# Trunk layer on eight cores: first weights issued beside x, last row pairs interleaved, code projection moved

### What does this kernel compute?

```python
def swiglu(h, w1, w3, w2):
    return (jax.nn.silu(h @ w1) * (h @ w3)) @ w2
...
        x = x + 0.5 * swiglu(rmsnorm(x, ffn1_norm[l]), ffn1_w1[l], ffn1_w3[l], ffn1_w2[l])
        x = x + hybrid_mixer(rmsnorm(x, mix_norm[l]), w_in[l], w_alpha[l], b_alpha[l], gla_head_norm[l],
                             w_up_a[l], pool_mix[l], pool_scale[l], w_up_b[l], w_mix_out[l])
        x = x + cross_attention(rmsnorm(x, xa_norm[l]), rmsnorm(mem, mem_norm[l]),
                                xa_wq[l], xa_wk[l], xa_wv[l], xa_wo[l])
        x = x + 0.5 * swiglu(rmsnorm(x, ffn2_norm[l]), ffn2_w1[l], ffn2_w3[l], ffn2_w2[l])
    return rmsnorm(x, final_norm)
```

### What was edited?

The first weights are issued without a wait, the second when x's first chunk has landed instead of behind the first weights; mem is issued when x's second chunk has landed. 64 more small matmuls follow the first sum of squares. Where the last row pair had the order FIRST_CHUNK_EARLY, now the last two have it, and they are interleaved: five products of pair 2, five of pair 3, then the last two of each. The sum of squares of pair 2 is taken chunk by chunk. The code projection of both chunks stands ahead of k's second chunk.

```diff
-DOWN_BANKS = [(6, 7, 2, 3, 5), (0, 1, 4, 5, 7)]
+DOWN_BANKS = [(6, 7, 2, 3, 6), (0, 1, 4, 5, 7)]
...
 def down_plan(t, layer, i):
 
-    if i < 3:
-        return STEADY
-    return SUMS_EARLY if layer == 1 and t + 1 < NT else FIRST_CHUNK_EARLY
+    if layer == 1 and t + 1 < NT:
+        return SUMS_EARLY if i == 3 else STEADY
+    return FIRST_CHUNK_EARLY if i >= 2 else STEADY
+
+
+def down_steps(t, layer):
+
+    steps = [(i, pos) for i in range(4) for pos in range(7)]
+    if down_plan(t, layer, 3) is FIRST_CHUNK_EARLY:
+        steps[14:] = [(i, pos) for part in (range(5), range(5, 7)) for i in (2, 3) for pos in part]
+    return steps
...
         def first_loads():
-            pool.wait_ge(S["xin00"], at("xin00", 0))
             load(("w13", 0, 0, 0), w13_d[0][0], ("up", 0, 0, 1, 1, 3), i=0)
-            pool.wait_ge(S["slot0"], at("slot0", "w13", 0, 0, 0))
+            pool.wait_ge(S["xin01"], at("xin01", 0))
             load(("w13", 0, 0, 1), w13_d[0][1], ("up", 0, 0, 3, 1, 3), i=1)
...
         load_chunk(1)
+        sp.wait_ge(S["xin11"], at("xin11", 1))
         sp.dma_start(out=memT[:], in_=mem_d).then_inc(S["mem"], tick16("mem"))
...
-                pe.wait_ge(S["sqsum"], at("sqsum", kind, t, 2))
+                pe.wait_ge(S["sqsum"], at("sqsum", kind, t, 2, c))
...
-            for i in range(4):
-                for n, bank, fresh, _ in down_plan(t, l, i):
+            for i, pos in down_steps(t, l):
+                for n, bank, fresh, _ in down_plan(t, l, i)[pos:pos + 1]:
...
-                    if i == 3 and n == 5 and down_plan(t, l, 3) is FIRST_CHUNK_EARLY:
+                    if i == 2 and n == 5 and down_plan(t, l, 3) is FIRST_CHUNK_EARLY:
                         ones("mix" if l == 0 else "fin", t, 0, NORM_BANK)
...
+                if s == 1:
+                    code(t)
                 for m in range(4):
                     proj(("k", t, m, s), ("k", t, m, s), wk_, m, 8, hT, s)
-            wc = v3(weights("code", t), 8, 32)
-            for s in range(2):
-                b = ring()
-                group(("code", t, s), b, ("code", t, s),
-                      [(banks[b][32 * (kc % 4):32 * (kc % 4) + 32, :], wc[:, kc, :], hT[:, kc, sl(s)], kc < 4, kc >= 4)
-                       for kc in range(8)], adds=True)
...
         ones("f1", 0, 0)
+        for i in range(64):
+            pe.matmul(banks[7][:, 0:128], onesD[:], onesV[:], start=True, stop=True)
...
-                if t == 0 and l == 0 and s == 0 and j == 1:
+                if t == 0 and l == 0 and s == 1 and j == 0:
                     squares("mem", 0, 0)
...
+            places = [(i, c) for i in range(4) for c in range(2)]
+            if down_plan(t, l, 3) is FIRST_CHUNK_EARLY:
+                places[4:] = [(2, 0), (3, 0), (2, 1), (3, 1)]
+            for i, c in places:
...
+        def chunk_summed(kind, t, c):
+            dve.wait_ge(S["sq"], at("sq", kind, t, c, 2))
+            dve.tensor_tensor(out=sqraw[:, c, 0, :], in0=sqraw[:, c, 0, :], in1=sqraw[:, c, 1, :], op=ALU.add).then_inc(
+                S["half"], tick("half", kind, t, 2, c))
+            dve.wait_ge(S["half"], at("half", kind, t, 2, c))
+            dve.tensor_tensor(out=sqacc[:, c], in0=sqacc[:, c], in1=sqraw[:, c, 0, :], op=ALU.add).then_inc(
+                S["sqsum"], tick("sqsum", kind, t, 2, c))
...
-                    if i > 0 and pos == 1:
+                    if i in (1, 2) and pos == 1:
                         down_summed(kind, t, i - 1)
+                    if i == 3 and pos == 1:
+                        chunk_summed(kind, t, 0)
+                    if i == 3 and pos == (5 if down_plan(t, l, 3) is FIRST_CHUNK_EARLY else 1):
+                        chunk_summed(kind, t, 1)
```

More of the change, by code:

```diff
@@ L871, in mem_work, with code @@
                               [(banks[b], pmx[:, g, :], wb[:, g, hf * 512:(hf + 1) * 512], True, True)])
+        def code(t):
+            wc = v3(weights("code", t), 8, 32)
+            for s in range(2):
+                b = ring()
+                group(("code", t, s), b, ("code", t, s),
+                      [(banks[b][32 * (kc % 4):32 * (kc % 4) + 32, :], wc[:, kc, :], hT[:, kc, sl(s)], kc < 4, kc >= 4)
+                       for kc in range(8)], adds=True)
         def mixer(t):
@@ L1120, in down_squares @@
                 act.wait_ge(S["mm"], at("mm", "ones", *before[0]))
+            elif i == 3:
+                act.wait_ge(S["sqsum"], at("sqsum", kind, t, 2, c))
             else:
@@ L1207, in ffn @@
             kind = "mix" if l == 0 else "fin"
-            for i in range(4):
-                if i == 3 and down_plan(t, l, 3) is FIRST_CHUNK_EARLY:
+            places = [(i, c) for i in range(4) for c in range(2)]
+            if down_plan(t, l, 3) is FIRST_CHUNK_EARLY:
+                places[4:] = [(2, 0), (3, 0), (2, 1), (3, 1)]
+            for i, c in places:
+                if (i, c) == (3, 0) and down_plan(t, l, 3) is FIRST_CHUNK_EARLY:
                     act.wait_ge(S["rstd"], at("rstd", *last_rest[0]))
@@ L1212, in ffn @@
                     act.wait_ge(S["ln"], at("ln", kind, t, "table"))
[L1213 to L1216, removed]
+                down_squares(kind, t, l, i, c)
+                if (i, c) == (3, 0) and down_plan(t, l, 3) is FIRST_CHUNK_EARLY:
+                    rest(kind, t, 0)
             before[0] = (kind, t, 1)
@@ L1595, in down @@
             former = {}
-            for i in range(4):
-                for pos, (n, bank, fresh, blocks) in enumerate(down_plan(t, l, i)):
+            for i, pos in down_steps(t, l):
+                for n, bank, fresh, blocks in down_plan(t, l, i)[pos:pos + 1]:
                     if i == 0:
@@ L1711, in mixer, with code_out @@
             kgT, smk, ogT, dfT, t1 = kgT2[t % 2], smk2[t % 2], ogT2[t % 2], dfT2[t % 2], t12[t % 2]
+            def code_out():
+                for s in range(2):
+                    key = ("code", t, s)
+                    dve.wait_ge(S["mm"], at("mm", *key))
+                    dve.tensor_scalar(out=aT[:, sl(s)], in0=banks[BANK.get(key, 0)], scalar1=small[:, O_ROW:O_ROW + 1],
+                                      scalar2=None, op0=ALU.add).then_inc(S["code"], tick("code", t, s))
             if t > 0:
@@ L1717, in mixer @@
                     scaled("mix", t, 1)
+                else:
+                    code_out()
                 for m in range(4):
@@ L1721, in mixer @@
                     dve.tensor_copy(out=kT[:, m, sl(s)], in_=banks[BANK.get(key, 0)]).then_inc(S["k"], tick("k", t, m, s))
[L1722 to L1726, removed]
             def fill(items):
```

### What did one profiled run look like?

One profiled execution on the slowest core, in us unless ns is written; L12 is line 12 of the kernel. 1 busy time (PEld: TensorE's weight loads), 2 busy tenths in 40 slices (PEclk: granted clock), 3 DMA queues, 4 the chain that ended last, 5 costly groups with the idle time before them and its releaser, 6 DMA issues.

```text
span 3016.9 us, 44757 instructions; the slowest of 8 cores (2989.3 to 3016.9 us)
## 1 busy us (share of the span) xinstructions
PE 2959.5 (98%) x14630; PEld 1384.3 (46%) x14630; DVE 1906.8 (63%) x2705; ACT 1132.7 (38%) x1608; POOL 184.6 (6%) x299
## 2 busy tenths in 40 slices
PE   7999999999999999999999999999999999999997
PEld 3544454444444455444444445444444444544443
DVE  3126477667687447667758646766757754676674
ACT  3121353454134145245324235435423414524431
POOL 1000000100000000010000000010000000001000
PEclk8889999999999999999999999999999999999999
DMA  9579542524874544424445453343445453522343
GB/s 182 93 140 210 110 80 47 150 46 83 203 158 120 120 68 80 120 57 74 131 121 117 149 99 71 57 126 56 84 149 124 115 134 60 95 70 57 69 115 119
DMA packets 47561, 321.19 MB, mean 106 GB/s; under 512 B 5808, under 2 KB 6512, under 8 KB 12144
## 3 DMA queue, kind: packets, MB, share of 16 engines
q0 software_dynamic: 37696, 258.23, 42.7%
q1 hardware_dynamic: 9648, 60.10, 5.5%
HBM read 452.79 MB, written 42.21 MB: 164 GB/s over the span
## 4 chain that ended last, share of the span: by engine, by line
PE 94%; DVE 3%; DMA 2%; issue 1%; ACT 0%; DVEq 0%; SPq 0%; ACTq 0%; POOLq 0%
PE psum_all L662 92%; DMA sb_sloth<-ffn_w 1%; PE psum_all L717 1%; PE psum_all L675 1%; DVE sb_hT L1437 0%; DVE sb_xbuf L1440 0%; DMA sb_xbuf<-x 0%; DVE sb_hT L1440 0%; DVE ov_ga_hi L1878 0%; DVE ov_pwA L1846 0%; DVE ov_pwB L1851 0%; DVE ov_dfT L1855 0%; DVE ov_t L1874 0%; DVE ov_nmx L1896 0%; DVE sb_xbuf L1608 0%
## 5 line engine op out<-in xcount | busy, mean ns | idle before, releaser
L662 PE MATMUL psum_all<-sb_hT,sb_sloth 128*128 128x512 f16 x6368 | 1442.5, 384 | 12.5 <-DMA sb_sloth<-ffn_w 12.2
L662 PEld LDWEIGHTS psum_all<-sb_hT,sb_sloth 128*128 128x128 f16 x6368 | 621.9, 99 | 765.4 <-issue 94.3
L662 PE MATMUL psum_all<-ov_T,sb_sloth 128*128 128x512 f16 x1512 | 346.9, 379 | 0.2
L662 PE MATMUL psum_all<-ov_gated,sb_sloth 128*128 128x512 f16 x1408 | 315.1, 379 | 0.0
L1608 DVE SCALAR_TENSOR_TENSOR sb_xbuf<-psum_all,sb_xbuf 128x512 f32<-128x512 f32 x237 | 161.8, 689 | 236.8 <-PE psum_all L662 236.3
L1123 ACT ACTIVATE ov_sqraw<-sb_xbuf 128x1024 bf16<-128x1024 f32 x64 | 65.0, 1051 | 469.4 <-DVE sb_xbuf L1608 469.4
L1511 DVE TENSOR_TENSOR ov_scratch<-psum_all,ov_scratch 128x1024 f32<-128x1024 f32 x126 | 153.6, 1224 | 121.4 <-PE psum_all L662 120.9
L662 PEld LDWEIGHTS psum_all<-ov_T,sb_sloth 128*128 128x128 f16 x1512 | 147.5, 98 | 179.6 <-issue 16.0
L1445 DVE TENSOR_TENSOR ov_gated<-psum_all,ov_sl 128x512 f16<-128x512 f32 x163 | 111.3, 687 | 177.3 <-PE psum_all L662 143.3
L662 PEld LDWEIGHTS psum_all<-ov_gated,sb_sloth 128*128 128x128 f16 x1408 | 137.8, 98 | 166.1
L1111 ACT ACTIVATE ov_sq<-sb_xbuf 128x2048 bf16<-128x2048 f32 x42 | 79.9, 1909 | 319.5 <-DVE sb_xbuf L1887 243.7
(11 more groups left out here) (204 smaller groups left out, 3237.4 us busy)
## 6 DMA issues: line engine op xcount, KB each, us to landing
sb_sloth<-ffn_w POOLq DMA_DIRECT2D x88, 1024.0 KB, 8.7
sb_sloth<-w_in POOLq DMA_DIRECT2D x44, 1024.0 KB, 9.4
sb_sloth<-w2k POOLq DMA_DIRECT2D x42, 1056.0 KB, 5.4
w2k<-sb_sloth SPq DMA_DIRECT2D x16, 1056.0 KB, 12.1
sb_xbuf<-x SPq DMA_DIRECT2D x14, 1024.0 KB, 17.8
out<-sb_xbuf SPq DMA_DIRECT2D x14, 1024.0 KB, 5.1
sb_sloth<-ffn_w POOLq DMA_DIRECT2D x16, 704.0 KB, 9.5
sb_slot<-w_up_a POOLq DMA_DIRECT2D x8, 1024.0 KB, 8.6
```

The costliest lines, as they stand in the source:

```text
L662: ins = pe.matmul(o, a, r, start=first, stop=last, skip_group_check=adds)
```

### What were the times without the change?

| what | value |
|---|---|
| time before, median of 3 runs | 3016.4 us (2996.33 to 3352.65) |
| profiled execution | 3018.44 us, span 3016.9 us |
| spans of the eight cores | 2989.3 to 3016.9 us |
| mean granted clock, die 0 / die 1 | 0.989 / 0.995 |
| TensorE matmul busy | 2959.5 us (98%) |
| VectorE / ScalarE busy | 1906.8 us (63%) / 1132.7 us (38%) |

### Faster or slower?

Slower: a run takes 0.65% more time than it did.

The changed kernel took 3022.3 us (median, lowest 3019.55) where the kernel before took 2997.39 us in the same comparison: ratio 1.0065, 95% interval 1.0044 to 1.0085, so it is slower by about 20 us. The ratio leaves out the runs in which a die was granted a clearly lower clock and the time rose by some per cent; the other runs are called undisturbed.

A forecast was written before the change was run, and what follows sets the result against it. TensorE was taken to bound the kernel, busy in 98% of the span, so only its waits counted. Savings of 3 us at the start and 3 us for the code took 3016.4 to 3010; forecast 3009 us, range 2991 to 3021.

The forecast's parts named there:

- The wait at the entry of the mixer: TensorE's 1.7 us wait at each mixer entry ends on VectorE; the interleaving does not cover it, so 6.7 us stay.
- The way to the other side: Fourth row's weights and sums in the first tile, and k's weights, late by 3 us at each of eight seams: 3035 us.
- The start: First product near 26 us at a higher clock, second weights ready at 34 to 35 us instead of 37.7: 3 us saved.
- The code projection: Placed ahead of k, it covers the wait of z for the code: 3.1 us in four waits go.
- The sum: Start and code projection together save 3 + 3 = 6 us, 0.2% of the kernel.
- Where the sum starts: Counted from 3016.4 us for the whole kernel, with slowest cores at 2991 to 3017 us between dies by granted clock.

### Why was the prediction wrong?

The main cause of the measured outcome: k's weights come too late at each of the four entries of the mixer, and TensorE waits for them before it starts q. Interleaving puts five products of the last row pair (12 us of TensorE) ahead of the last product of the third pair, and the slot for k's weights comes free only with that product. With TensorE's wait for k's weights alone moved behind the first chunk of q, the changed kernel fell from 3019.6-3025.1 us to runs of 2992.5 to 3000.1 us (and one of 3021.1, with two cores at a granted clock of 0.984); with k's load alone held back in the kernel before, that kernel rose from about 2995 to 3020.0 and 3022.1 us.

- **The wait at the entry of the mixer: the step that failed.** The prediction said that this wait ends on VectorE and that its 6.7 us in four waits therefore stay. Before the change VectorE did end it, but TensorE's program waits there for two more things, q's weights and k's, and the second had only some 8 us to spare in the second tile: issued 16.8 us ahead of the end of the down projection, landed 8.5 us later. After the change it was issued 4.2 us ahead, took 10 us, and the four waits together became 23.9 us on the profiled core. That is 17.2 us more. The profile names VectorE for the long wait too, but q starts 0.6 to 0.8 us behind the landing of k's weights on every core and in every tile. That the interleaving would cover nothing there was right: with the wait for k's weights moved the four waits are 6.7 us again, and the median core of that kernel, 2989.7 us, is no shorter than without the interleaving (2988.3).
- **What it costs beyond the wait.** The prediction had no term for the clock. After waits of 5.3 to 6.6 us TensorE was granted 0.50 (1.2 GHz) at first, and q's first 16 matmuls took 5.10, 6.44, 6.02 and 6.24 us in the four tiles instead of 3.61 each: 23.8 - 14.4 = 9.4 us more. After the old waits of 1.7 us the clock stayed at 1.00. The Trainium skill, "TensorE: Matmul & The Clock Gate", "What's actually happening", says that the throttled state is the default and that activity releases it; the trace agrees, with 1.00 up to the wait, 0.50 behind it and 1.00 again from 1040 us.
- **The way to the other side was the right one, with the wrong size.** The prediction named k's weights, with a slot free 12 us later, as part of its strongest way to a slower kernel, at 3 us in each of eight seams, and left it out of its sum (by its own terms this way comes to 3016.4 + 24 - 3.1 = 3037 us, not to the 3035 it gave). It acts in the four mixer entries, where the wait for k's weights stands ahead of q in TensorE's program, at (17.2 + 9.4) / 4 = 6.7 us each. The Trainium skill, same page, "Step-by-step: what each phase is for", says that matmuls stay in program order and only weight loads are pulled ahead; that agrees with q standing behind a wait that it doesn't need.
- **The start: the 3 us did not come.** Predicted were x's second half 4 us later, a first product near 26 us, second weights no longer waited for from 34 to 35 us on, and 3 us saved. Measured: x 7.4 us later (20.4 against 13.0 us), the first product at 28.2 us, 1.4 us later than before, and the matmuls on the second weights at 37.2 us against 37.7. The 64 warming matmuls took 4.20 us. By the sum of squares of mem, 96 matmuls in, the three profiled kernels with the new start stand at 51.2 to 52.8 us (24 cores, median 51.9) and the three with the old start at 50.3 to 54.2 us (median 51.3): the wait for the weights was exchanged for a later x, and no gain is left.
- **The code projection: right.** Its waits of 3.1 us are gone, and a tile of the kernel without interleaving takes 720.5 us from entry to entry instead of 721.3 (2460.81 - 1740.30, 2484.15 - 1762.88).
- **The sum.** With the interleaving taken out, the rest of the change took 2.2 us off the median core (2990.5 to 2988.3 us over the undisturbed runs without slower cores); 6 us were predicted, and the code's 3.1 us alone are more than the 2.2. The timed ratio, 0.998 [0.9953, 1.0007], can't tell this from nothing. The loss adds up as well: averaged over the eight cores of the profiled run the four waits grew from 6.7 to 22.5 us and the matmuls behind them took 23.2 us instead of 14.4, together 24.6 us; moving the wait for k's weights behind q took 23.6 us off the mean core (3013.5 to 2989.9 us).
- **Where the sum starts.** The prediction counted from 3016.4 us, the median of three runs, and took the spread of 2991 to 3017 us for one between dies. It lies between cores: in the profiled run two cores of one die took 3016.6 and 3016.9 us and the other six 2989.3 to 2998.1. Over twenty runs the kernel before has a median of 2997.39 us, and 6 us less would be 2991.4, so the measured 3022.3 us missed the prediction's working by 31 us; that it lies only 13 us from the predicted 3009 is luck.
- **Which core is the slowest.** After the change the eight cores fall into two groups 11 us apart (about 3007 and 3018 us). In each of the fourteen undisturbed runs one core of every neighbouring pair (0 and 1, 2 and 3, 4 and 5, 6 and 7) is 6 to 13 us longer than the other, not always the same one. In the profiled run the longer four came to the end of the down projection before the first mixer 5.8 us later (292.9 against 287.1 us on average), and their k weights took 8.8 to 10.5 us to land instead of 8.1 to 9.2, so that they waited 25.0 us in all instead of 19.9. What makes one of a pair slower was not tried.

### What carries over to other kernels?

When products are reordered, list for every weight buffer which product reads it last, who loads into it next, and where the consumer's wait for that load stands in the program: the slack is from issue and landing to that wait, not to the first use. A wait placed far ahead of its use is free until something moves, and then it holds work that doesn't need it; put each wait directly ahead of what reads the data. When a wait of the main engine grows past a few us, count the slow matmuls behind it too: here they were a third of the loss.

### What did the runs show of the hardware?

In three profiled kernels TensorE waited 1.7 us ahead of q, and in the three with late weights 3.8 to 7.0 us, each on eight cores and in four tiles. After each of the short waits the next 16 matmuls took 3.61 us; after each of the long ones they took 4.9 to 6.6 us, 1.3 to 2.9 us more. In the second tile of the changed kernel the granted clock was 0.50 when TensorE came out of 6.6 us of waiting.

The kernel before has undisturbed runs that are 22 us longer. In the profiled one of them the loss comes from the first 200 us: two cores of one die (2 and 3) were granted 0.81 from 50 to 200 us, and none of the others was. The busy time by stretch of core 2:
```profile
50.00:100.00 50.00, 50.00 (x228) 24.67 (x227) 11.05 (x20) 10.53 (x16) 2.64 (x5) 0.81 0.70 115
100.00:150.00 50.00, 50.00 (x236) 25.43 (x235) 9.77 (x14) 8.14 (x14) 2.64 (x5) 0.81 0.62 104
150.00:200.00 50.00, 50.00 (x213) 22.93 (x212) 13.55 (x20) 11.94 (x20) 2.11 (x4) 0.81 0.75 146
200.00:250.00 50.00, 46.97 (x216) 21.02 (x215) 24.39 (x34) 10.76 (x19) 2.63 (x5) 0.99 0.78 150
```
These two cores entered the first mixer at 313.9 and 315.1 us, the other six at 288.3 to 297.7. The Trainium skill, "TensorE: Matmul & The Clock Gate", "Seeing it yourself", tells of a current limiter that grants 13 of 16 clock pulses, which is 0.81; it has the whole die fall to that level; in this trace only two of its four cores did, and it ended while TensorE went on without a gap (busy 5.00 of 5 us from 200 to 205 us at 0.91, and again from 205 to 210 us at 1.00). Kernels with the old start had runs of this kind in 11 of 36 undisturbed ones (8 of 28 of the kernel before, five of them known by their time alone, and 3 of 8 of the two experiments built on it, with two or four such cores), those with the new start in 1 of 27. That the start makes the difference is suggested by these counts; no run separates it, as the first weights, the later mem and the 64 matmuls were always changed together.
